# A hybrid encoder block on eight cores: shorter warm-up, spread norm chain, and small steps moved to VectorE

**Profile.** How to read it: one execution, slowest core, us unless ns; L and a number is a source line. 1 busy time by engine, 2 the same in 40 slices (tenths; PEclk the granted TensorE clock), 3 DMA queues, 4 the chain that set the end, 5 groups by cost and what they waited for, 6 DMA issues and landing times.

```text
span 164.0 us, 2377 instructions; the slowest of 8 cores (161.5 to 164.0 us)
## 1 busy us (share of the span) xinstructions
PE 150.7 (92%) x702; PEld 123.3 (75%) x702; DVE 128.9 (79%) x126; ACT 110.7 (67%) x121; POOL 15.6 (10%) x28
## 2 busy tenths in 40 slices
PE   6949999989997899999999999999999999999920
PEld 6827888778875787887888888888888888886820
DVE  0429356888778999989997996999989958929951
ACT  3458349697693957799696587969568649179041
POOL 3272005000005240000000000000000000000030
PEclk9995999999999999999999999999999999999995
DMA  4999999999999999999999999999999999920003
GB/s 116 231 307 336 322 311 358 348 344 344 330 356 338 352 344 334 338 358 290 304 336 350 350 326 348 352 326 344 356 340 334 358 328 356 320 79 4 0 0 128
DMA packets 8043, 47.92 MB, mean 292 GB/s; under 512 B 928, under 2 KB 928, under 8 KB 3040
## 3 DMA queue, kind: packets, MB, share of 16 engines
q1 hardware_dynamic: 7888, 47.52, 86.6%
q10 hardware_dynamic: 144, 0.26, 0.4%
HBM read 47.25 MB, written 0.52 MB: 291 GB/s over the span
## 4 chain that ended last, share of the span: by engine, by line
PE 65%; DMA 10%; DVE 7%; ACT 5%; issue 5%; SPq 4%; POOL 2%; DVEq 0%; ACTq 0%; POOLq 0%
PE bank L707 56%; DMA raw<-weights 10%; DVE w_lo L490 4%; SPq L285 3%; PE bank L743 2%; ACT w_hi L372 2%; PE bank L721 2%; POOL zt L352 1%; PE bank L734 1%; PE bank L737 1%; SPq L294 1%; ACT mixer L407 1%; ACT mixer L439 1%; PE bank L771 1%; ACT mixer L471 1%
## 5 line engine op out<-in xcount | busy, mean ns | idle before, releaser
L490 DVE TENSOR_TENSOR w_lo<-raw,w_hi 128x2048 fp32r<-128x2048 f32 (+2 forms) x51 | 101.6, 2022 | 11.0 <-ACT w_hi L372 7.8
L372 ACT ACTIVATE w_hi<-raw 128x2048 fp32r<-128x2048 f32 (+2 forms) x51 | 83.3, 1675 | 3.3 <-DMA raw<-weights 3.1
L707 PE MATMUL bank<-w_hi,xt_hi 128*128 128x512 f32 x96 | 28.0, 405 | 2.4 <-ACT w_hi L372 2.4
L707 PE MATMUL bank<-w_lo,xt_hi 128*128 128x512 f32 x96 | 27.6, 400 | 0.5 <-DVE w_lo L490 0.5
L707 PE MATMUL bank<-w_hi,xt_lo 128*128 128x512 f32 x96 | 26.8, 392 | 0.0
L707 PEld LDWEIGHTS bank<-w_lo,xt_hi 128*128 128x128 f32 x96 | 18.0, 190 | 5.5 <-issue 2.0
L707 PEld LDWEIGHTS bank<-w_hi,xt_hi 128*128 128x128 f32 x96 | 17.5, 191 | 6.1 <-issue 3.0
L707 PE MATMUL bank<-w_lo,left_hi 128*128 128x512 f32 x76 | 20.8, 393 | 0.3
L707 PEld LDWEIGHTS bank<-w_hi,xt_lo 128*128 128x128 f32 x96 | 18.0, 188 | 3.9
L707 PE MATMUL bank<-w_hi,left_lo 128*128 128x512 f32 x76 | 20.6, 392 | 0.2 <-DVE left_lo L613 0.2
L707 PE MATMUL bank<-w_hi,left_hi 128*128 128x512 f32 x76 | 20.4, 391 | 0.0
(11 more groups left out here) (93 smaller groups left out, 107.4 us busy)
## 6 DMA issues: line engine op xcount, KB each, us to landing
raw<-weights SPq DMA_DIRECT2D x39, 1024.0 KB, 16.4
raw<-weights SPq DMA_DIRECT2D x8, 512.0 KB, 11.8
raw<-weights SPq DMA_DIRECT2D x3, 256.0 KB, 17.4
raw<-head SPq DMA_DIRECT2D x1, 480.0 KB, 4.3
raw<-x_t_rest SPq DMA_DIRECT2D x1, 384.0 KB, 7.0
pool_map_head_sb<-pool_map_head SPq DMA_DIRECT2D x1, 288.0 KB, 16.3
out<-mixer ACTq DMA_DIRECT2D x1, 256.0 KB, 2.5
out<-mixer SPq DMA_DIRECT2D x1, 256.0 KB, 2.8
```

Source lines behind the costliest of these rows:

```text
L372: nc.scalar.activation(w_hi[:, in_split(n)], raw[:, in_raw(n)], ACT.Copy).then_inc(w_hi_ready, 1)
L490: nc.vector.tensor_tensor(w_lo[:, in_split(n)], raw[:, in_raw(n)], w_hi[:, in_split(n)].bitcast(F32), ALU.subtract).then_inc(w_lo_ready, 1)
L707: done = nc.tensor.matmul(target(p), stationary, moving, start=first and i == 0, stop=last and i == 3 * p.nk - 1)
```

**Starting point.**

- median of 2 runs: 165.69 us (165.63 to 165.75)
- profiled execution, its own time: 165.78 us
- span of its slowest core (core 6): 164.0 us; the eight cores 161.5 to 164.0
- busy: TensorE, VectorE, ScalarE, GpSimd: 150.7, 128.9, 110.7, 15.6 us
- mean granted TensorE clock, core 6: 0.977
- TensorE's named waits: 2.4 (w_hi, L707), 1.5 (ones), 1.4 (L385, the b copy), 0.5 (w_lo), 0.2 (left_lo L613) us
- HBM over the span: 291 GB/s
- weight transfers: the last issued at 129.2 us, landing after a median 16.4 us (1 MB)

**Computes.**

```python
def rmsnorm(x, g):
    r = lax.rsqrt(jnp.mean(x * x, axis=-1, keepdims=True) + EPS)
    return (x * r) * g

# x (1, 1024, 1024), D_FF 4096, one layer, float32
xn = rmsnorm(x, norm_mix_g)
proj = xn @ w_in                                  # (1024, 2048)
h, gate_b, gate_c, v = split(proj, 4)             # 512 columns each
z = gate_c * h
conv = conv_w[0] * z[t-2] + conv_w[1] * z[t-1] + conv_w[2] * z[t]
y_conv = gate_b * conv
y_pool = multiscale_causal_pool(v, pool_w, pool_scale)   # windows 2, 4, 8, 16
x = x + concat(y_conv, y_pool) @ w_out
hid = square(relu(rmsnorm(x, norm_mlp_g) @ w_ff1))
x = x + hid @ w_ff2
return rmsnorm(x, norm_final_g)
```

**Change tried.** The diff does these things. Warm-up products go from 13 to 10. The activations' high and low halves of blocks 2 to 7 come in one run ahead of the third piece. In the first norm VectorE's Newton step and ScalarE's copy of v come one piece later than the mean and the root. The halo gates' two small products go from GpSimd to VectorE, the convolution starts with the last tap (which needs no halo) and stands one piece earlier, and y's low half goes from GpSimd to VectorE. The residual additions after the out projection and the low activations behind them stand one piece earlier. The first hidden chunk's square and low half stand one piece earlier. In the tail VectorE squares the last quarter, and a Heron step, 1 / (root/2 + mean/(2 root)) written with quarter factors, takes the Newton step's place. The order of the weight transfers is as before.

```diff
@@ -69,10 +69,10 @@
 RELU_LAG = [2] + [3] * (CHUNKS - 3) + [2, 1]
-SQUARE_LAG = [2] * (CHUNKS - 1) + [1]
+SQUARE_LAG = [1] + [2] * (CHUNKS - 2) + [1]
 TRANSPOSE_LAG = [1] + [2] * (CHUNKS - 2) + [1]
 HIDDEN_HI_LAG = [4] + [5] * (CHUNKS - 2) + [3]
-HIDDEN_LO_LAG = [4] + [5] * (CHUNKS - 2) + [3]
+HIDDEN_LO_LAG = [3] + [5] * (CHUNKS - 2) + [3]
@@ -97,7 +97,7 @@
-WARM_UPS = 13
+WARM_UPS = 10
@@ -345,16 +346,6 @@
-            pool.wait_ge(gate_parts_ready, 1)
-            nc.gpsimd.tensor_tensor(gates[:, :, :], gate_parts[:, :, 0, :], gate_parts[:, :, 1, :],
-                                    ALU.add).then_inc(gates_ready, 1)
-            pool.wait_ge(gates_ready, 1)
-            nc.gpsimd.tensor_tensor(zt[:, :, 0:LOOK_BACK], gates[:, 0:JB, :], gates[:, JB:, :],
-                                    ALU.mult).then_inc(z_halo_ready, 1)
-            pool.wait_ge(y_hi_ready, 1)
-            nc.gpsimd.tensor_tensor(y_lo[:, 0:JB, :], by_block(y_sb), y_hi[:, 0:JB, :].bitcast(F32),
-                                    ALU.subtract).then_inc(y_ready, 1)
-
@@ -390,9 +381,8 @@
             nc.scalar.activation(halo_t[:, :, 0:HALO], halo_scaled_t[:, :, :], ACT.Copy).then_inc(halo_hi_ready, 1)
-            activations_hi(0, range(PAIR, JB))
+            activations_hi(0, range(PAIR, KB))
             split_hi(2)
-            activations_hi(0, blocks_of(1))
             split_hi(3)
@@ -409,7 +399,7 @@
-
+                if n == H_END + 2:
                     act.wait_ge(piece_done, V_END + 1)
@@ -434,10 +424,10 @@
                     act.wait_ge(zt_ready, 1)
-                    act.wait_ge(z_halo_ready, 1)
                     for j in range(JB):
-                        nc.scalar.activation(conv[0][:, j, :], zt[:, j, 0:T], ACT.Copy,
-                                             scale=cols[:, COL_TAPS + j:COL_TAPS + j + 1]).then_inc(tap0_ready, 1)
+                        tap = COL_TAPS + LOOK_BACK * JB + j
+                        nc.scalar.activation(conv[0][:, j, :], zt[:, j, LOOK_BACK:], ACT.Copy,
+                                             scale=cols[:, tap:tap + 1]).then_inc(last_tap_ready, 1)
                     act.wait_ge(piece_done, B_END + 1)
@@ -465,14 +455,14 @@
-            for i, at in enumerate((wide(0), *QUARTERS)):
+            for i, at in enumerate((wide(0), QUARTERS[0])):
                 act.wait_ge(added, i + 1)
...
             act.wait_ge(part_mean_ready, 2)
-            act.wait_ge(squared, 7)
-            nc.scalar.activation(root[:, 2:3], sumsq[:, 6:7], ACT.Sqrt, scale=1.0 / D,
+            act.wait_ge(last_squared, 1)
+            nc.scalar.activation(root[:, 2:3], sumsq[:, 6:7], ACT.Sqrt, scale=0.25 / D,
                                  bias=part_mean[:, 2:3]).then_inc(root_ready, 1)
@@ -534,9 +524,8 @@
             split_lo(1)
-            activations_lo(0, range(PAIR, JB))
+            activations_lo(0, range(PAIR, KB))
             split_lo(2)
-            activations_lo(0, blocks_of(1))
             split_lo(3)
@@ -550,6 +539,7 @@
                                             ALU.add).then_inc(mean_ready, 1)
+                if n == H_END + 1:
                     dve.wait_ge(mean_ready, 1)
@@ -565,32 +555,41 @@
                                                        ALU.subtract).then_inc(pool_ready, 1)
-                if n == B_END + 3:
-
+                if n == B_END + 2:
+                    dve.wait_ge(gate_parts_ready, 1)
+                    nc.vector.tensor_tensor(gates[:, :, :], gate_parts[:, :, 0, :], gate_parts[:, :, 1, :],
+                                            ALU.add).then_inc(gates_ready, 1)
+                    dve.wait_ge(gates_ready, 1)
+                    nc.vector.tensor_tensor(zt[:, :, 0:LOOK_BACK], gates[:, 0:JB, :], gates[:, JB:, :],
+                                            ALU.mult).then_inc(z_halo_ready, 1)
                     dve.wait_ge(zt_ready, 1)
-                    for k in range(1, TAPS):
+                    dve.wait_ge(z_halo_ready, 1)
+                    for i, k in enumerate(range(LOOK_BACK - 1, -1, -1)):
                         for j in range(JB):
-                            if k == 1:
-                                dve.wait_ge(tap0_ready, j + 1)
+                            if i == 0:
+                                dve.wait_ge(last_tap_ready, j + 1)
                             else:
...
                             tap = COL_TAPS + k * JB + j
-                            nc.vector.scalar_tensor_tensor(conv[k % 2][:, j, :], zt[:, j, k:k + T], cols[:, tap:tap + 1],
-                                                           conv[1 - k % 2][:, j, :], ALU.mult,
-                                                           ALU.add).then_inc(conv_step, 1)
+                            nc.vector.scalar_tensor_tensor(conv[1 - i][:, j, :], zt[:, j, k:k + T], cols[:, tap:tap + 1],
+                                                           conv[i][:, j, :], ALU.mult, ALU.add).then_inc(conv_step, 1)
                     dve.wait_ge(conv_step, 2 * JB)
...
                                             ALU.mult).then_inc(y_done, 1)
+                if n == B_END + 3:
+                    dve.wait_ge(y_hi_ready, 1)
+                    nc.vector.tensor_tensor(y_lo[:, 0:JB, :], by_block(y_sb), y_hi[:, 0:JB, :].bitcast(F32),
+                                            ALU.subtract).then_inc(y_ready, 1)
                 for half in range(NH):
-                    if n == OUT_END[0] + 2 + half:
+                    if n == OUT_END[0] + 1 + half:
...
                                                 ALU.add).then_inc(mixed, 1)
+                if n == OUT_END[0] + 2:
+                    activations_lo(1, blocks_of(0))
                 if n == OUT_END[0] + 3:
-                    activations_lo(1, blocks_of(0))
-                if n == OUT_END[0] + 4:
                     activations_lo(1, blocks_of(1))
@@ -628,14 +627,29 @@
                                                x[:, at], ALU.mult, ALU.add).then_inc(added, 1)
-            first_mean(1, 4).then_inc(part_mean_ready, 1)
+
+            dve.wait_ge(squared, 5)
+            nc.vector.tensor_scalar(part_mean[:, 1:2], sumsq[:, 4:5], 0.25 / D, 0.25 * EPS, ALU.mult,
+                                    ALU.add).then_inc(part_mean_ready, 1)
+            dve.wait_ge(added, 3)
+            nc.vector.scalar_tensor_tensor(squares[:, QUARTERS[1]], x[:, QUARTERS[1]], 1.0, x[:, QUARTERS[1]], ALU.mult, ALU.mult,
+                                           accum_out=sumsq[:, 6:7]).then_inc(last_squared, 1)
             dve.wait_ge(part_mean_ready, 1)
-            add_mean(part_mean[:, 2:3], part_mean[:, 1:2], 5).then_inc(part_mean_ready, 1)
+            dve.wait_ge(squared, 6)
+            nc.vector.scalar_tensor_tensor(part_mean[:, 2:3], sumsq[:, 5:6], 0.25 / D, part_mean[:, 1:2], ALU.mult,
+                                           ALU.add).then_inc(part_mean_ready, 1)
             dve.wait_ge(part_mean_ready, 2)
-            add_mean(meansq[:, 3:4], part_mean[:, 2:3], 6).then_inc(mean_step, 1)
+            dve.wait_ge(last_squared, 1)
+            nc.vector.scalar_tensor_tensor(meansq[:, 3:4], sumsq[:, 6:7], 0.25 / D, part_mean[:, 2:3], ALU.mult,
+                                           ALU.add).then_inc(mean_step, 1)
+            dve.wait_ge(root_ready, 2)
+            nc.vector.reciprocal(guess[:, 2:3], root[:, 2:3]).then_inc(newton_step, 1)
+            dve.wait_ge(newton_step, 4)
             dve.wait_ge(mean_step, 3)
-            newton_correction(1, slice(2, 3), slice(3, 4))
-            nc.vector.tensor_tensor(final_rstd[:, :], guess[:, 2:3], correction[:, 2:3], ALU.mult).then_inc(final_rstd_ready, 1)
+            nc.vector.scalar_tensor_tensor(newton[:, 2:3], meansq[:, 3:4], guess[:, 2:3], root[:, 2:3], ALU.mult,
+                                           ALU.add).then_inc(newton_step, 1)
+            dve.wait_ge(newton_step, 5)
+            nc.vector.reciprocal(final_rstd[:, :], newton[:, 2:3]).then_inc(final_rstd_ready, 1)
             dve.wait_ge(final_rstd_ready, 1)
...
             nc.vector.scalar_tensor_tensor(result[:, wide(1)], x[:, wide(1)], final_rstd[:, :], gain[:, wide(1)],
```

More of the change, by code:

```diff
@@ L208, in build @@
         gates_ready, z_transposed, zt_ready, part_mean_ready = sem("gates_ready"), sem("z_transposed"), sem("zt_ready"), sem("part_mean_ready")
-        z_halo_ready, tap0_ready, conv_step = sem("z_halo_ready"), sem("tap0_ready"), sem("conv_step")
+        z_halo_ready, last_tap_ready, conv_step = sem("z_halo_ready"), sem("last_tap_ready"), sem("conv_step")
         b_ready, b_transposed = sem("b_ready"), sem("b_transposed")
@@ L214, in build @@
         quarter_done, all_but_last_added = sem("quarter_done"), sem("all_but_last_added")
+        last_squared = sem("last_squared")
         added, gained, scaled, scaled_first = sem("added"), sem("gained"), sem("scaled"), sem("scaled_first")
```

**Predicted.** TensorE was taken to bound the kernel almost from 12 us to 157 us. Norm chain 0.53, gates 1.37, hidden low half 0.2 and tail 0.4 sum to 2.5 us; 165.69 - 2.5 gives 163.2 us, range 161.8 to 164.9 us.

**Effect.** Faster: a run takes 1.2% less time than it did.

The changed kernel took 163.9 us (median of 11 runs, 163.29 to 164.79), against 165.8 us before (10 runs beside them). The ratio is 0.9879, with a 95% interval of 0.9853 to 0.9906: 1.6 to 2.4 us less, about 2.0 us.

What follows compares the result with a forecast made beforehand.

Steps and rivals of the forecast that it cites:

- The gates are the largest term; all 1.37 us go.: At the halo gates: starting from the last tap readies b about 2.4 us sooner, removing TensorE's 1.37 us wait for b.
- the hidden steps: At the first hidden chunk: its earlier low half saves 0.2 us.
- the fuller queue of VectorE: Near 50 us, part of the strongest way to no gain: VectorE's fuller queue hands back half a us or more.
- The norm chain, 0.53 us in the sum.: In the first norm: spreading the chain starts the next low-half weight about 1.5 us earlier, clearing the 0.53 us wait at 33.36 us.
- The weight stream has run about ten us ahead by the end.: Toward the kernel's end: the weight stream's lead of about ten us leaves nearly all of the 2.5 us on the path.
- At the start I expect nothing.: At the start: ten warm-ups end about 1.2 us sooner, but 2.39 us are waited at 12.21 us anyway; counted as zero.
- Slower early products: At the start: slower products after the shorter warm-up would still fit into the 2.39 us wait at 12.21 us.
- In the tail 0.4 us.: From the last square to final_rstd: squares overlap on two engines and two small VectorE steps go, saving 0.4 us.

**Why the time fell by 2.0 us, and where the prediction's terms were off.**

**Outcome.** Forecast were 163.2 us and a range of 161.8 to 164.9 us; measured were 163.9 us and a ratio of 0.9879 (0.9853 to 0.9906). The direction and the range held, the gain was 2.0 us where 2.5 us had been summed up. That the sum came so near is in part luck: the terms were together some 0.4 us too small, and about 0.8 us of losses, late waits for weights and a later start, were not in it.

**The main cause** is the middle of the kernel, from the gates to the first hidden chunk. With only these parts changed the kernel took 164.17 against 165.64 us, ratio 0.9913 (0.9883 to 0.9943). It rests on one removed wait: before, ScalarE stood 2.47 us for a small GpSimd product of the halo; now the convolution starts from the last tap, which needs no halo, so b is copied 2.3 us sooner after the transposes of z, and the stretch from the transposes of z to those of b fell from 6.61 to 5.08 us on every variant that has it. But this alone gave nothing (ratio 1.002), since TensorE then waited 0.99 us for the first residual addition, which VectorE did behind one more weight split than in the changed kernel. With the addition one piece earlier as well it gave nothing either (1.001): now TensorE waited 1.22 us for the first hidden square. Only with that square one piece earlier too did the gain stay.

**"The gates are the largest term; all 1.37 us go."** The prediction held that b, ready sooner, would take TensorE's whole wait for it away. The mechanism was right and the size nearly (1.53 us). What the prediction missed is that the term was conditional. It counted the earlier residual additions as nothing and the hidden steps as 0.2 us, when they were what kept the 1.5 us from coming back as a wait. By their own stages they are worth 0.17 us: the stretch from the first to the second hidden chunk fell from 9.10 to 8.64 us, and the one before it rose from 10.50 to 10.79 us. The rise is a wait for a weight split that now stands behind the second residual addition and the low activations: on core 1 it ends at 63.19 us, and TensorE's weight loads stand idle for 0.46 us before 63.30 us. It is there with the gates part undone as well. So the fuller queue of VectorE, which the prediction feared might hand back half a us or more, took back 0.3 us, and not through the gates.

**The norm chain, 0.53 us in the sum.** The first norm's Newton step and the copies of v stand one piece later, so that a weight split no longer comes too late. This term was mis-sized: the stretch from the row transposes to the pool sums fell by 0.96 us. The 0.53 us was the idle time between TensorE's products, whose ends in the trace are modelled; its weight loads had stood idle for 0.92 us at the same place. With the norm chain alone put back, only 0.4 us of this came back in the mean span of the cores (161.2 against 160.8 us).

**"The weight stream has run about ten us ahead by the end."** From this the prediction took it that what is won early is kept. This step failed. At the very end the stream is indeed 8.6 us ahead (before: last landing at 147.1 us, last product over at 155.6 us, means of the cores), but the tight part lies earlier. And the stream did not get faster with the rest: the last piece lands at 146.8 us in the changed kernel, so TensorE, some 2 us earlier, catches up with it. The changed kernel, on core 1 (timeline):

```profile
114.05 1.92 ACT L363 ACTIVATE w_hi<-raw 128x2048 fp32r<-128x2048 f32 x1 [1.62 <-PE bank L721]
...
116.14 2.29 DVE L480 TENSOR_TENSOR w_lo<-raw,w_hi 128x2048 fp32r<-128x2048 f32 x1 [1.25 <-ACT w_hi L363]
...
118.58 1.16 PE L721 MATMUL bank<-w_lo,left_hi 128*128 128x512 f32 x4 [0.82 <-DVE w_lo L480]
...
119.58 1.92 ACT L363 ACTIVATE w_hi<-raw 128x2048 fp32r<-128x2048 f32 x1 [1.11 <-DMA raw<-weights]
```

ScalarE waits for a landing, VectorE for ScalarE, TensorE for VectorE: the piece is split as soon as it lands and that is too late. (The first line names TensorE as what ended the wait, because one of its pieces ended at that moment; the place that this split needs had been free well before, and the trace has its weights landing at 113.91 us, 0.14 us ahead of it. The last line, a later piece, names the landing itself.) The mean over the cores of the stretch from the second to the eighth hidden chunk rose from 65.5 to 66.2 us. The core that had started earliest waits most: core 1, which reached the row transposes at 18.3 us, needed 68.7 us, and core 5, at 20.4 us, the undisturbed 65.46 us; between them the order does not hold (core 0, at 20.05 us, needed 66.7 us, core 3, at 19.3 us, 65.5 us). With half of two weight pieces not transferred (1 MB less) the mean is 65.7 us, in one execution whose cores reached the row transposes 0.4 us later. So some of each further microsecond won early is lost again. How much is shown only in part. In the mean span of the cores the norm chain gave 0.4 of 0.9 us and the gates part, taken out of the full change, 0.7 of 1.5 us; in the profiled executions the stretch from the second hidden chunk to the last product was then 0.3 and 0.4 us shorter than with the full change (75.5 and 75.4 against 75.8 us). The rest of what is missing is not explained, and lies within what a few executions leave uncertain.

**"At the start I expect nothing."** This was said of the shorter warm-up and of the new order of the activations. For the warm-ups nothing speaks against this: with 13 again, the cores' mean span was 160.85 us against 160.79 us. The time of the slowest core was 164.22 against 163.9 us, with intervals that overlap, so a small gain of the ten is not excluded. Slower early products did fit into the wait: core 4 ran at a granted clock of 0.50 (1.2 GHz) from 8 to 11 us and still began its third piece at 11.62 us, as before the change (11.64 us in the median). Which cores then meet a stretch of lower clock behind that wait differs from execution to execution: 3 of 8 before, 4 of 8 after. It costs each of them about 1.3 us, since from the third piece to the row transposes a core took 7.3 us or about 8.6 us. The Trainium skill ("TensorE: Matmul & The Clock Gate", Part 1, on what is actually happening) says that the array's default state is throttled, that activity releases it, and that the watch on it runs free of the kernel's start. The traces agree so far as other cores have the low clock in each execution. Over all profiled executions at full clock the kernels with the old order of activations had it on 10 of 32 cores, those with the new order on 19 of 40, and the row transposes stood at 19.3 and 19.9 us in the mean. So the new activation order may cost the start up to half a microsecond; no run has isolated it, and this stays open.

**"In the tail 0.4 us."** The last squares on two engines and fewer small steps on VectorE were to give this. It was 0.33 us (2.95 to 2.62 us from the last product to final_rstd).

**The balance** of the profiled executions, in means over the cores: the norm chain 0.90, the gates 1.53, the additions and hidden steps 0.15 and the tail 0.33 us make 2.91 us; the stretch from the second hidden chunk to the last product gives 0.49 us of it back. From the row transposes to final_rstd that is 139.13 - 136.70 = 2.43 us, less 0.29 us for the later row transposes (19.45 to 19.74 us), makes 2.1 us; the times say 2.0 us.

**What to carry to other kernels.**

Where small steps stand between the pieces of a stream on an in-order engine, a wait that is removed only pays when the next step in line on that engine is moved up as well; here it took the next two steps, the residual addition and the square, before anything was won. So do not discard a part because it gave nothing alone. Read the stream's lead where it is smallest, as the waits of the engine that takes the landings, and not from its distance at the end. Compare stages between marks of one core: a start that differs by 2 us between cores hides terms of half a microsecond.

**What the runs showed of the hardware that was not expected.**

GpSimd's small steps were slow because of what VectorE did beside them. In the kernel before, GpSimd's product of 128 x 8 elements took 2.07 us, and y's low half, 128 x 512, took 2.76 us. On VectorE in the changed kernel they took 0.17 and 0.69 us:

```profile
46.31 0.17 DVE L563 TENSOR_TENSOR zt<-gates 128x8 f32<-128x8 f32 x1
...
52.48 0.69 DVE L582 TENSOR_TENSOR left_lo<-mixer,left_hi 128x512 fp32r<-128x512 f32 x1
```

But most of GpSimd's time was waiting, as the kernel before shows on core 6 (the first line holds two splits, one right behind the other):

```profile
47.18 4.51 DVE L490 TENSOR_TENSOR w_lo<-raw,w_hi 128x2048 fp32r<-128x2048 f32 x2 [0.74 <-ACT w_hi L372]
...
49.69 2.07 POOL L352 TENSOR_TENSOR zt<-gates 128x8 f32<-128x8 f32 x1
...
55.67 2.29 DVE L490 TENSOR_TENSOR w_lo<-raw,w_hi 128x2048 fp32r<-128x2048 f32 x1 [0.18 <-ACT w_hi L372]
...
56.36 2.76 POOL L355 TENSOR_TENSOR left_lo<-mixer,left_hi 128x512 fp32r<-128x512 f32 x1 [4.61 <-ACT left_hi L445]
...
58.20 3.08 DVE L490 TENSOR_TENSOR w_lo<-raw,w_hi 128x2048 fp32r<-128x2048 f32 x1 [0.23 <-PE bank L707]
```

The weight split beside the small product ends at 51.69 us and the product at 51.76 us, 0.07 us later. The split beside y's low half ends at 57.96 us and takes its usual 2.29 us; y's low half ends 1.16 us after it, so about 1.2 us is an estimate of its own work. The next split starts while y's low half still runs, ends 2.16 us after it, and takes 3.08 us. These distances are the same within 0.02 us on all eight cores. So GpSimd's steps and the weight splits did not share here but took turns: whichever of the two began second stood until the first was done. In the changed kernel the pool bands on GpSimd (26.21 to 27.50 us on core 1) do the same to the split beside them, which ends 2.15 us after them:

```profile
26.41 3.24 DVE L480 TENSOR_TENSOR w_lo<-raw,w_hi 128x2048 fp32r<-128x2048 f32 x1 [0.37 <-ACT w_hi L363]
```

The Trainium skill ("GPSIMD Engine Reference", section 8, key points) states that GpSimd shares its SBUF interfaces with VectorE and that VectorE's instructions with two SBUF inputs contend with it; the split has two, and both traces agree. So the 2.47 us that ScalarE stood for the halo product was for the most part the wait for one weight split of VectorE, and on VectorE itself the product costs 0.17 us.
